# Strassen's scheme for ten pairs of 128-row blocks of the branch gates, with the residual loaded later

## The diff under test

The output blocks 2j and 2j+1 of gate q form a pair: 256 output rows, 1024 features, 512 tokens. Rows, features and tokens are each cut in half, and for ten of the twelve pairs (all but j = 0 of gates 0 and 1) seven quarter products take the place of eight. Each quarter product has four feature tiles and three matmuls for each, 256 columns wide. The terms T0 to T3, sums and differences of quarters of H, are made once, on VectorE and ScalarE, beside the first two pairs; T3 is written over a quarter of H, which ScalarE does only after `("gl", 1, 1)`. The weight sums of each pair are made on VectorE in two more raw buffers, so a pair has four blocks to split (the second of them 512 columns wide) where it had two. VectorE adds the quarter products out of PSUM, and ScalarE takes tanh of the sums. The weight blocks are laid out on the host so that quarters used together arrive together. The load of the residual, 2 MB, with the gains waits for the last gate product and stands behind four `o2` steps; before, it was issued ahead of the stage.

```diff
--- before.py
+++ after.py
@@ -471,13 +471,31 @@
     o += parts[2] + [("gs", 4)] + parts[3] + [("gs", 5)]
     for m in range(6):
         o += [("glu", m)] + [("spair", m - 1)] * (m > 0)
-    o += [("spair", 5), ("xback",)]
-    for m in range(8):
+    o += [("spair", 5)] + gates_of_branches()
+    o += [("o2", k) for k in range(4)] + [("xback",)] + [("o2", k) for k in range(4, 8)]
+    o += [("tile", 0), ("tile", 1), ("o2t", 2), ("tile", 2), ("o2t", 3), ("tile", 3)]
+    return o
+
+
+def gates_of_branches():
+
+    o, built = [], [("quarter", n) for n in range(5)]
+    for j in range(4):
         for q in range(3):
-            o += [("gl", q, m), ("proj", q, m)]
-        o += [("join", m)]
-    o += [("o2", k) for k in range(8)] + [("tile", 0), ("tile", 1), ("o2t", 2), ("tile", 2), ("o2t", 3), ("tile", 3)]
+            if (q, j) in SEVEN:
+                o.insert(max(t for t, s in enumerate(o) if s[0] == "proj"), ("weight sum", q, j, 0))
+                o += [("weight sum", q, j, 1)] + [("seven", q, j, i) for i in range(4)] + [("proj", q, 2 * j)]
+                o += [("join", 2 * j)] * (q == 2) + [("proj", q, 2 * j + 1)] + [("join", 2 * j + 1)] * (q == 2)
+                continue
+            for m in (2 * j, 2 * j + 1):
+                o += [("gl", q, m)] + built[:1] + [("proj", q, m)] + built[1:2]
+                built = built[2:]
     return o
+
+
+SEVEN = {(q, j) for j in range(4) for q in range(3)} - {(0, 0), (1, 0)}
+QUARTERS = {"a11b11": (0, 0), "a12b21": (4, 0), "s4b22": (4, 256)}
+TERMS = {"s1t1": 0, "s2t2": 1, "s3t3": 2, "a22t4": 3}
@@ -524,6 +542,9 @@
         return [(("w_out2", s[1], 0, 1024), 1024, True)]
     if s[0] == "fl":
         return [(("w_fl", 0, 0, 96), 96, True)]
+    if s[0] == "seven":
+        q, j, i = s[1:]
+        return [(("w_gl", q * 8 + 2 * j + i, 0, 1024) if i < 2 else ("sums", (q, j), 0, 1024), 512 if i == 1 else 1024, True)]
     if s[0] == "tm" and s[3] == 0:
         return [((s[1], (s[2], i), 0, 1024), 1024, True) for i in (0, 1)]
     g = gemm_of(s)
@@ -789,6 +810,10 @@
         as_time = lambda x: x.rearrange("p (j t) -> p j t", t=8)
         quads = lambda x: x.rearrange("p (i j) -> p i j", j=64)
         X2 = sbuf("X2", [P, 4, 1024], 134)
+        T_h = [sbuf(f"T{n}h", [P, 4, 256], kb, F32R)[:, :, :] for n, kb in enumerate((134, 142, 50))] + [H_h[:, 0:4, 256:512]]
+        T_l = [sbuf(f"T{n}l", [P, 4, 256], kb, F32R)[:, :, :] for n, kb in enumerate((138, 146, 198))] + [H_l[:, 0:4, 256:512]]
+        tq = sbuf("tq", [P, 3, 4, 256], 162)
+        part = sbuf("part", [P, 4, 256], 218)
         xrow = sbuf("xrow", [P, 4, 512], 134)
         o2h, o2l = sbuf("o2h", [P, 5, 1024], 58, F32R), sbuf("o2l", [P, 5, 1024], 78, F32R)
         gains = sbuf("gains", [P, 1024], 198)
@@ -952,6 +977,41 @@
                             last = e.matmul(o, wlo[:, i, c], hi(k)[:, t0:t1], start=False, stop=(k == kt - 1))
                         events = [("gemm", s, t0)] * (k0 + 8 >= kt) + [("used", p)] * (t0 == cols[-1][0])
                         last.then_inc(*gemm_done.mark(*events))
+
+            def seven(s):
+
+                _, q, j, part_of = s
+                p = plan.first[s]
+                i = plan.pair[p] % PAIRS
+                todo = ((("a11b11", 0), ("a22t4", 512)), (("a12b21", 0),), (("s1t1", 0), ("s2t2", 512)), (("s3t3", 0), ("s4b22", 512)))[part_of]
+                PE.wait_ge(at("high", p))
+                for group in [todo] if part_of >= 2 else [(x,) for x in todo]:
+                    for name, c0 in group:
+                        b = bank((name, q, j), ring_of_gemms[0])
+                        if name in TERMS:
+                            PE.wait_ge(at("term", TERMS[name]))
+                        hi, lo = (PAIR["H"][n] if name in QUARTERS else None for n in (0, 1))
+                        for k in range(4):
+                            if name in QUARTERS:
+                                k0, t0 = QUARTERS[name]
+                                xh, xl = hi(k0 + k)[:, t0:t0 + 256], lo(k0 + k)[:, t0:t0 + 256]
+                            else:
+                                xh, xl = T_h[TERMS[name]][:, k, :], T_l[TERMS[name]][:, k, :]
+                            w = whi[:, i, c0 + k * 128:c0 + k * 128 + 128]
+                            e.matmul(ps[:, b, 0:256], w, xh, start=(k == 0), stop=False)
+                            e.matmul(ps[:, b, 0:256], w, xl, start=False, stop=False)
+                    for name, c0 in group:
+                        b = bank_of((name, q, j))
+                        PE.wait_ge(at("split" if c0 else "first half", p))
+                        for k in range(4):
+                            if name in QUARTERS:
+                                k0, t0 = QUARTERS[name]
+                                xh = PAIR["H"][0](k0 + k)[:, t0:t0 + 256]
+                            else:
+                                xh = T_h[TERMS[name]][:, k, :]
+                            last = e.matmul(ps[:, b, 0:256], wlo[:, i, c0 + k * 128:c0 + k * 128 + 128], xh, start=False, stop=(k == 3))
+                        events = [("used", p)] * (name == todo[-1][0]) + [("gemm", ("gl", q, 2 * j + 1), 0)] * (name == "s4b22")
+                        last.then_inc(*gemm_done.mark(("product", name, q, j), *events))
 
...
@@ -1911,6 +1973,31 @@
                     ACTE.wait_ge(at("gemm", s, 0))
                     e.activation(gt2[:, i, :], ps[:, bank_of((s, 0)), :], ACT.Tanh, scale=0.5, bias=V("bmerge", q * 8 + m)).then_inc(
                         *a_func.mark(("tanh gl", q, m), ("out of", (s, 0))))
+                elif k == "quarter":
+                    n = s[1]
+                    if n != 3:
+                        t = (0, 2, 1, None, 3)[n]
+                        ACTE.wait_ge(at("term made", t))
+                        if t == 3:
+                            ACTE.wait_ge(at("gemm", ("gl", 1, 1), 0))
+                        e.copy(T_h[t], tq[:, (1, 0, 2, None, 1)[n], :, :]).then_inc(*x_high.mark(("term high", t)))
+                elif k == "seven":
+                    _, q, j, i = s
+                    if i == 0:
+                        ACTE.wait_ge(at("product", "a11b11", q, j))
+                        if (q, j) != (2, 0):
+                            ACTE.wait_ge(at("first free", q, j))
+                        e.copy(part[:, 0, :], ps[:, bank_of(("a11b11", q, j)), 0:256]).then_inc(
+                            *a_moved.mark(("first kept", q, j), ("out of", ("a11b11", q, j))))
+                    elif i == 1:
+                        for h in (0, 1):
+                            take(ACTE, gr_ring, (q, 2 * j + h))
+                    elif i == 3:
+                        for h in (1, 0):
+                            m = 2 * j + h
+                            x = gt2[:, slot("gr", (q, m)), :]
+                            ACTE.wait_ge(at("gate sums", q, m))
+                            e.activation(x, x, ACT.Tanh, scale=0.5, bias=V("bmerge", q * 8 + m)).then_inc(*a_func.mark(("tanh gl", q, m)))
                 elif k == "join":
                     m = s[1]
                     if m == 0:
@@ -2776,6 +2863,84 @@
                 elif k == "mpair":
                     if s[1] % 2:
                         low_part("ym2", s[1], ym[:, s[1], :])
+                elif k == "quarter":
+                    n = s[1]
+                    H = lambda k0, t0: (H_h[:, k0:k0 + 4, t0:t0 + 256].bitcast(F32), H_l[:, k0:k0 + 4, t0:t0 + 256].bitcast(F32))
+                    whole = lambda i, k0, t0: e.tensor_tensor(tq[:, i, :, :], *H(k0, t0), ALU.add).then_inc(*v_step.mark())
+                    differ = lambda i, a, b, t: e.tensor_tensor(tq[:, i, :, :], tq[:, a, :, :], tq[:, b, :, :], ALU.subtract).then_inc(
+                        *v_made.mark(("term made", t)))
+
+                    def low_term(t, i):
+                        DVE.wait_ge(at("term high", t))
+                        e.tensor_tensor(T_l[t], tq[:, i, :, :], T_h[t].bitcast(F32), ALU.subtract).then_inc(*v_xlow.mark(("term", t)))
+
+                    if n == 0:
+                        DVE.wait_ge(at("gemm", ("glu", 5), 0))
+                        whole(0, 0, 256)
+                        whole(1, 0, 0)
+                        after_last()
+                        differ(1, 0, 1, 0)
+                    elif n == 1:
+                        whole(2, 4, 256)
+                        after_last()
+                        differ(0, 2, 0, 2)
+                        low_term(0, 1)
+                    elif n == 2:
+                        after_last()
+                        differ(2, 2, 1, 1)
+                        low_term(2, 0)
+                    elif n == 3:
+                        low_term(1, 2)
+                        whole(1, 4, 0)
+                        after_last()
+                        differ(1, 1, 2, 3)
+                    else:
+                        low_term(3, 1)
+                elif k == "weight sum":
+                    _, q, j, i = s
```

(58 more changed lines are left out.)

## What the kernel has to compute

```python
h = rms_norm(x, g_norm[l])
z = h @ w_in[l]
q, k, v, fl, gf, u, gs, qm, gm, gl = split_cols(z)      # gl has 3 * 1024 columns
...
gates = jax.nn.sigmoid(gl + b_merge[l]).reshape(Bn, L, N_BRANCH_2, D_MODEL)
merged = (gates[:, :, 0] * (y_fox @ w_proj_fox[l])
          + gates[:, :, 1] * (y_s5 @ w_proj_s5[l])
          + gates[:, :, 2] * (y_mem @ w_proj_mem[l]))
x = x + merged @ w_out[l]
return rms_norm(x, g_final)
```

## The kernel as it stood

| | |
|---|---|
| median of 3 runs | 1985.7 us (1985.49 to 1986.25) |
| the profiled execution: time, span | 1987.4 us, 1986.1 us |
| TensorE busy (matmul) | 1938.2 us, 98% of the span |
| its weight loads | 1587.4 us, 80% |
| VectorE, ScalarE, GpSimd busy | 1079.4, 898.9, 877.3 us |
| chain of waits that ended last | TensorE 92%, VectorE 2%, ScalarE 2%, the rest 1% or less each |
| granted TensorE clock, mean | 0.995 of full speed |
| gates' stage, every stretch of 20 us from 1720 to 1920 | TensorE busy 20.00 us, clock 1.00 |

### One profiled run, no edit

The page is one execution under the profiler, slowest core; times in us unless marked ns, Lnnn a source line. Parts: engine busy times, 40 slices in busy tenths (PEclk is TensorE's granted clock), DMA queues, the critical chain, the costliest instruction groups (busy, mean ns, idle before and its releaser), DMA issues.

```text
span 1986.1 us, 28017 instructions
## 1 busy us (share of the span) xinstructions
PE 1938.2 (98%) x11035; PEld 1587.4 (80%) x11035; DVE 1079.4 (54%) x1802; ACT 898.9 (45%) x1713; POOL 877.3 (44%) x672
## 2 busy tenths in 40 slices
PE   5999999999999999999999999999999999999998
PEld 4868787878788877888888888888688778888886
DVE  5577879695466645664544440345765576511114
ACT  3555656564455544233444342344655454422223
POOL 1323333233533326564454444454474461655543
PEclk9999999999999999999999999999999999999999
DMA  8255353533322117664333324336123323433231
GB/s 307 65 171 183 108 190 117 182 125 120 96 69 60 44 40 292 226 227 159 96 97 94 105 83 150 98 115 186 52 76 84 78 59 106 159 98 95 89 110 70
DMA packets 92322, 242.41 MB, mean 122 GB/s; under 512 B 28192, under 2 KB 31392, under 8 KB 90784
## 3 DMA queue, kind: packets, MB, share of 16 engines
q1 hardware_dynamic: 88784, 231.98, 37.1%
q10 hardware_dynamic: 3408, 8.65, 1.1%
HBM read 223.14 MB, written 14.29 MB: 120 GB/s over the span
## 4 chain that ended last, share of the span: by engine, by line
PE 92%; DVE 2%; ACT 2%; SPq 1%; DMA 1%; POOL 1%; issue 1%; ACTq 0%; DVEq 0%
PE ps L943 23%; PE ps L944 23%; PE ps L952 22%; PE ps L1273 3%; PE ps L1348 2%; PE ps L1335 2%; PE ps L1323 1%; PE ps L1250 1%; PE ps L1410 1%; PE ps L1007 1%; PE ps L1014 1%; PE ps L1008 1%; DMA modwb<-in_w_mod 1%; PE ps L947 1%; PE ps L1429 1%; PE ps L1233 1%
## 5 line engine op out<-in xcount | busy, mean ns | idle before, releaser
L2843 POOL TENSOR_TENSOR wlo<-raww,whi 128x512 fp32r<-128x512 f32 x207 | 282.3, 1364 | 688.7 <-ACT whi L1475 688.2
L1475 ACT CAST whi<-raww 128x1024 fp32r<-128x1024 f32 (+2 forms) x279 | 279.4, 1006 | 174.3 <-PE ps L952 146.6
L2844 POOL TENSOR_TENSOR wlo<-raww,whi 128x512 fp32r<-128x512 f32 x207 | 284.2, 1373 | 0.0
L943 PE MATMUL ps<-hT_h,whi 128*128 128x512 f32 (+1 forms) x688 | 252.7, 377 | 1.2 <-ACT whi L1475 0.6
L944 PE MATMUL ps<-hT_l,whi 128*128 128x512 f32 (+1 forms) x688 | 245.6, 366 | 0.0
L943 PE MATMUL ps<-H_h,whi 128*128 128x512 f32 x480 | 189.4, 395 | 0.6 <-DVE sq L2075 0.4
L944 PE MATMUL ps<-H_l,whi 128*128 128x512 f32 x480 | 187.1, 390 | 0.0
L952 PE MATMUL ps<-hT_h,wlo 128*128 128x512 f32 (+1 forms) x688 | 152.0, 363 | 0.0
L943 PEld LDWEIGHTS ps<-hT_h,whi 128*128 128x128 f32 x688 | 130.4, 190 | 25.9 <-issue 3.4
L944 PEld LDWEIGHTS ps<-hT_l,whi 128*128 128x128 f32 x688 | 130.5, 190 | 22.3 <-issue 1.9
L2075 DVE SCALAR_TENSOR_TENSOR gt<-gt,ps 128x512 f32<-128x512 f32 x40 | 27.5, 688 | 200.6 <-PE ps L952 177.6
(11 more groups left out here) (590 smaller groups left out, 4417.5 us busy)
## 6 DMA issues: line engine op xcount, KB each, us to landing
ec<-csd SPq DMA_DIRECT2D x32, 1024.0 KB, 8.1
raww<-in_w_up SPq DMA_DIRECT2D x44, 512.0 KB, 3.5
modr<-in_w_mod SPq DMA_DIRECT2D x32, 512.0 KB, 5.7
raww<-in_w_xbc SPq DMA_DIRECT2D x24, 512.0 KB, 3.9
raww<-in_w_gl SPq DMA_DIRECT2D x24, 512.0 KB, 3.6
raww<-in_w_z SPq DMA_DIRECT2D x16, 512.0 KB, 3.7
raww<-in_w_g SPq DMA_DIRECT2D x16, 512.0 KB, 3.6
raww<-in_w_os SPq DMA_DIRECT2D x16, 512.0 KB, 3.9
```

The lines of the kernel that those rows point to most:

```text
L943: e.matmul(o, whi[:, i, c], hi(k)[:, t0:t1], start=(k == 0), stop=False)
L1475: e.copy(o, x.rearrange("p (k c) -> p k c", c=64) if p == plan.first["dt", 0] else x).then_inc(*w_high.mark(("high", p)))
L2843: e.tensor_tensor(o[:, 0:512], x[:, 0:512], h[:, 0:512].bitcast(F32), ALU.subtract).then_inc(*p_wlow.mark(("first half", p)))
L2844: e.tensor_tensor(o[:, 512:1024], x[:, 512:1024], h[:, 512:1024].bitcast(F32), ALU.subtract).then_inc(*p_wlow.mark(("split", p), ("raw fre ...
```

## On the chip

The edit cost 0.82% of the run time.

The changed kernel takes 2001.5 us (median of 6 runs, 1998.6 to 2007.2) where the kernel before takes 1985.6 us (1983.2 to 1987.1): a ratio of 1.0082, 95% interval 1.0072 to 1.0092, so 15.9 us slower. The forecast was 1981.0 us with a range up to 1986.0.

The account below looks back on a forecast made before the run. TensorE was taken to bound the gates' stage; 8.7 us gross gain less 2.0 for the T3 copy and cast and 2 for late low parts gave 4.7 us, so 1981.0 us, 8 times in 10 between 1977.5 and 1986.0.

Parts of the forecast that it names:

- the price of the products: Gates' stage on TensorE: 256-column matmuls at 0.119 us, a pair 10.0 us for 10.9, 8.7 us gross over ten pairs.
- the copy of T3: ScalarE's copy over a quarter of H precedes the next projection's weight cast: TensorE waits 2.0 us with handovers, once.
- the residual's later load: The later residual load, like weight sums and quarter terms, fits into idle time of its engine; no cost.
- the waits behind joins: ScalarE's third-block cast waits for a join, three times; its low part 0.5 to 1 us late each, 2 us in all.
- The rival that was named: VectorE's work slows GpSimd: 12.5 us splitting for 10.0 us of products, about 1991 us; slower by over 0.2%: 0.10.

## Looking back

### Why the prediction was wrong

The kernel was forecast at 1981.0 us, faster; it takes 2001.5 us instead of 1985.6, 15.9 us more.

**The main cause: the joins' place in the in-order queues.** A join merges three gated projections on VectorE; ScalarE then makes its high part and GpSimd its low part. In the pairs' order two joins, with one projection of 2.7 us between them, stand ahead of weight blocks that TensorE uses up in 1.4 to 2.9 us each. ScalarE waits 3.6 us for VectorE to make a join, then makes its high part, and only then casts the next block; GpSimd likewise makes the join's low part first. Of TensorE's 15.5 us of waits (0.5 before), 13.5 stand behind joins: three times 3.0 us and once 0.5 among the products, and 4.0 us ahead of the output products. With the joins' additions on VectorE among the next seven products, their ScalarE and GpSimd parts behind them, and the step that writes T3 one place later, the same products with the same splits took 1986.7 us against 1986.0 before: 15 us of the loss were the order of steps. The pairs' order alone, without any quarter product, made the old kernel 6 us slower (1991.2 us).

**Right: the price of the products.** The forecast took 0.119 us for a matmul of 256 columns and 0.87 us of gain for a pair. A pair measured 10.08 us against 10.88, 0.80 us of gain, 8.0 in all for the forecast 8.7.

**Right: the copy of T3.** ScalarE's copy of T3 stands before the cast of the next projection's weights, and was forecast to hold TensorE up for 2.0 us, once; the wait was 2.01 us, and moving the step took it away.

**Right: the residual's later load costs nothing.** It is issued at 1954.9 us and takes 8.9 us to land; in the tiles VectorE waits for TensorE, as before (from 1969.1 us on), and not for this load.

**Wrong: the waits behind joins, 2 us forecast.** The forecast had ScalarE's cast of a pair's third block wait for a join, three times, and its low part 0.5 to 1 us late each time. That is the right place and in part the right mechanism. It overlooked that the first join of the pair falls ahead of the second block's cast in the same way, and that the cast itself comes late, not only the low part. Three times 3.0 us and 0.5 were measured, 9.5 for the forecast 2.

**Missing: the output products.** No term stood for them. Before, the last join had a full gate product between it and the one ahead of it; in the pairs' order the second-last join holds up a cast, this a low part on VectorE, and this the reading of the bank that the output product needs: 4.0 us. With the order alone in the old kernel, 3.5 us were measured.

**Missing: what a wait does to the clock.** The sum counted waits at their idle time. Behind four places with waits TensorE ran at the lower clock for a stretch (granted clock 0.91 over 20 us), 7.2 us in all. The nine waits also cost about 0.17 us each beyond their idle time, since matmuls otherwise overlap.

**The rival that was named was real, but not the reason.** It had GpSimd slowed by VectorE's new work, with about 1 us of waiting in every pair and 1991 us in all. Both are slowed: an addition of 512 columns on VectorE takes 1.1 to 1.7 us beside GpSimd instead of 0.69, a half block on GpSimd 1.7 instead of 1.3. But pairs with no join ahead of them have no wait among their products; with the weight sums cut to 32 columns, 13.8 of 15.5 us of waits remained (1998.7 us); and with the joins out of the way GpSimd's halves of 1.7 us were always there in time for the products. The slowing does lengthen the join itself (1.41 and 1.60 us for its two additions instead of 0.69 each), so it has a share in the waits; how large, no run isolates. The first move alone, of the joins to behind the first and second part of the next products, did not tell the two causes apart: it left 8.3 of 13.5 us (1994.7 us), as the rival would have it.

**What stays open.** Moving the joins' parts on two engines left 7.1 us of waits, which eat up nearly all of the 8.0 us that the products gain. By the trace 4.9 us of them come from VectorE's share of the join, which still frees the gate buffers late; the other 2.2 us are a wait for a low part at the output products. Whether the kernel with that moved too would come out below the one before is not shown.

### What to carry to other kernels

When a change cuts the time of one engine's block, list for every in-order engine what stands in its queue between two feeds of that block, and count how long the block now covers it: a step that cost nothing behind 5.4 us of matmuls cost 3.0 us behind 1.4 to 2.9. Moving a blocking step in one engine's queue alone hands the wait to the next (ScalarE, then GpSimd, then VectorE here); here moving it in two of the three brought the kernel only back to the old time (1986.7 against 1986.0 us), and all three were not tried. And price a wait of the engine that bounds the kernel above its idle time: here nine waits of 15.5 us cost about 24 with the low clock behind them.

### What the runs showed of the hardware

- TensorE's clock behind short waits was not the same from one execution to the next. Behind the 2.0 us wait at the copy of T3 the starts lay 0.43 us apart for 3.1 us in the changed kernel; with the weight sums cut to 32 columns the same wait of 2.0 us had a granted clock of 1.00 in its stretch of 20 us. The kernel with the joins among the next products and the T3 step one place later, whose waits are 0.5 to 2.1 us and follow each other by 3.5 us or more (2.1 us in the changed kernel), had 1.00 in every stretch from 1720 to 1960 us. The changed kernel's runs spread over 8.6 us (mean granted clock 0.995 in the fastest, 0.988 in the slowest), those of the kernel before over 3.9 us.
- VectorE was slowed beside GpSimd where both its operands lay in SBUF: the join's first addition (L2953) took 1.41 us at 1826.09 us beside GpSimd and 0.69 us at 1946.89 us with GpSimd idle. The instruction that reads a projection out (L2162), whose second operand lies in PSUM, took 0.67 to 0.69 us throughout. The Trainium skill, in "SBUF — State Buffer", section "Who interferes with whom", says that a VectorE instruction with two SBUF inputs contends with a GpSimd instruction that reads SBUF, its second input coming through an interface that both share; by that, the trace agrees.
